# Sums of squares kept by quarter of the columns in the norms of a recurrent decoder's mixers

## What was changed

The sums of squares of a head are written by quarter of the columns: quarter q goes to row q of the head's block of 32 partitions, in 136 columns, with four accumulating matmuls that each place one row. The l2 norm puts queries and keys side by side (272 columns). Root and reciprocal then work on 136 columns (272 in the l2 norm) in place of 544, and a spread of one half is two matmuls of 136 columns per head in place of one of 272. In retention's norm DVE no longer takes forget-gate tiles between the steps of the chain; it takes them after the norm's sample states. The constants lose the matrix `spr`, and `sel` gets ones in two more blocks.

```diff
-                    for h in range(2):
+                    for q in range(4):
                         for i in range(H):
-                            mm = pe.matmul(B[32 * i:32 * i + 32, h, 0:HALF], hot[:, j, :], sq[i][:, h * HALF:(h + 1) * HALF],
-                                           start=first, stop=last, skip_group_check=True)
+                            mm = pe.matmul(B[32 * i:32 * i + 32, 0, j * QUARTER:(j + 1) * QUARTER], quarter_row(q),
+                                           sq[i][:, q * QUARTER:(q + 1) * QUARTER], start=q == 0, stop=q == 3,
+                                           skip_group_check=True)
...
                     for i in range(H):
                         acquire(i)
-                        pe.matmul(B[:, i, 0:HALF], spr[32 * i:32 * i + 32, j, :],
-                                  RWO[32 * i:32 * i + 32, half * HALF:(half + 1) * HALF], start=True, stop=True
-                                  ).then_inc(full[i], 1)
+                    for q in range(2):
+                        for i in range(H):
+                            mm = pe.matmul(B[:, i, q * QUARTER:(q + 1) * QUARTER], sel[32 * i:32 * i + 32, 2 * half + q, :],
+                                           RWO[32 * i:32 * i + 32, j * QUARTER:(j + 1) * QUARTER], start=True, stop=True)
+                            if q:
+                                mm.then_inc(full[i], 1)
...
-                def rows_of():
+                def rows_of(width):
                     k.next(sig("root_ready"))
                     release(0, 1)
-                    k.link(dve.reciprocal(RWO[:, :], RWO[:, :]))
+                    k.link(dve.reciprocal(RWO[:, 0:width], RWO[:, 0:width]))
                     say("rows_ready")
...
                             release(b, b + 1)
-                            fill(1, limit)
...
-                    fill(SUMS_FILL[n], limit)
-                    rows_of()
-                    fill(ROOT_FILL[n], limit)
+                    later = 0 if n == 1 else 1
+                    fill(later * SUMS_FILL[n], limit)
+                    rows_of(QUARTER)
+                    fill(later * ROOT_FILL[n], limit)
...
-                        fill(2, limit)
+                        fill(later * 2, limit)
                     low_part(z, 1)
-                    fill(1, limit)
+                    fill(later, limit)
                     for half in range(2):
                         sample_states(n, half)
-                        fill(4, limit)
+                        fill(later * 4, limit)
...
-                def root(rows, scale, sums):
+                def root(width, scale, sums):
                     early_table()
                     k.next(sig(sums))
-                    f(halves(rows), B[:, 0:2, 0:HALF], ACT.Sqrt, scale=scale, bias=epsc).then_inc(sig("root_ready"), 1)
+                    f(RWO[:, 0:width], B[:, 0, 0:width], ACT.Sqrt, scale=scale, bias=epsc).then_inc(sig("root_ready"), 1)
```

More of the change, by code:

```diff
@@ L72 @@
 C_SPR = C_SEL + H * P
-C_JOIN = C_SPR + 2 * P
+C_JOIN = C_SPR
 C_ONE = C_JOIN + 16
@@ L117, in constants @@
         c[:, C_HOT + 32 * j + j] = 1
-        c[j::32, C_SPR + j * P:C_SPR + (j + 1) * P] = 1
     for h in range(H):
@@ L122, in constants @@
             c[32 * k + h, C_KIND + k] = 1
-        for p0 in (0, 32):
+        for p0 in (0, 32, 64, 96):
             c[p0 + h, C_SEL + h * P:C_SEL + (h + 1) * P] = 1
@@ L408, in trunk @@
     by_head, by_kind = C[:, C_HEAD:C_KIND], C[:, C_KIND:C_KIND + 3]
-    spr = C[:, C_SPR:C_SPR + 2 * P].rearrange("p (i j) -> p i j", i=2)
     pick_seq = ident.rearrange("p (h b t) -> p h b t", h=H, b=NS)
@@ L1767, in _ @@
                     elif n == 11:
-                        rows_of()
+                        rows_of(2 * QUARTER)
                         k.next(full[3])
@@ L2541, in _ @@
                     elif n == 10:
-                        root(RWO[:, :], 1.0, "sums_done")
+                        root(2 * QUARTER, 1.0, "sums_done")
                 fill(4, RG_END)
@@ L2668, in out_norm @@
                     fill(SUMS_FILL[n], limit)
-                    root(RWO[:, :], 1.0 / P, "sums_done")
+                    root(QUARTER, 1.0 / P, "sums_done")
                     fill(ROOT_FILL[n], limit)
```

## The computation

```python
def _rmsnorm(x, g):
    xf = x.astype(jnp.float32)
    y = xf * lax.rsqrt(jnp.mean(xf * xf, axis=-1, keepdims=True) + EPS)
    return (y * g.astype(jnp.float32)).astype(x.dtype)

def _l2norm(x):
    return x * lax.rsqrt(jnp.sum(x * x, axis=-1, keepdims=True) + EPS)
...
    mu = jnp.mean(o_b, axis=-1, keepdims=True)
    var = jnp.mean(jnp.square(o_b - mu), axis=-1, keepdims=True)
    o_b = (o_b - mu) * lax.rsqrt(var + EPS) * jax.nn.silu(
        cols['ret_g'].astype(f32).reshape(B, L, N_HEADS, HEAD_V))
...
    f_gate = jax.nn.sigmoid(z_f) + lb_h * jax.nn.sigmoid(-z_f)
    log_f = jnp.log(jnp.maximum(f_gate, F_TINY))
    k_c = (1.0 - lb_h) * jax.nn.sigmoid(-z_f)
```

## Baseline

| what | value |
| --- | --- |
| median of three runs | 2589.89 us (2588.99 to 2590.53) |
| profiled execution, its span in the trace | 2589.36 us, 2587.6 us |
| TensorE matmul busy, mean granted clock | 2451.4 us (95%), 0.971 of full |
| DVE, ScalarE, GpSimd busy | 46%, 27%, 54% |
| reciprocals of 128 x 544 in the mixer norms (L1710) | 8, 28.4 us in all |
| TensorE's first spread matmul (L1112) waits for the rows to be ready (L1522) | 13.8 us in 4 waits, longest 5.2 |
| the same wait, HGRN2's norm, each layer | 1.6 us |
| L1112 waits for a bank to be released (L1517) | 8.6 us in 4 waits, all but 0.1 us in the l2 norms |
| the sample-state matmuls (L1180) wait for a bank | 5.5 us in 4 waits, longest 2.6 |
| DVE idle between the last forget-gate tile and the next branch, layer 0 | 43.1 us |

### Profiler output for the unedited kernel

How to read it: one execution, slowest core, us unless ns; L and a number is a source line. 1 busy time by engine, 2 the same in 40 slices (tenths; PEclk the granted TensorE clock), 3 DMA queues, 4 the chain that set the end, 5 groups by cost and what they waited for, 6 DMA issues and landing times. The chain is left out here.

```text
span 2587.6 us, 48727 instructions
## 1 busy us (share of the span) xinstructions
PE 2451.4 (95%) x19926; PEld 2342.9 (91%) x19926; DVE 1194.9 (46%) x1875; ACT 697.1 (27%) x1318; POOL 1408.7 (54%) x1140
## 2 busy tenths in 40 slices
PE   5989999989999999999989899999899998999998
PEld 4879898979998989999978799889799998999998
DVE  4654424241643566346356634241518434761652
ACT  3431222121012145135134222220210211550540
POOL 2552434557556845755855432356575577457565
PEclk8999999999999999999999899999999999999999
DMA  8730112322412723333365201142133242223322
GB/s 325 259 112 25 34 42 78 99 66 83 126 50 74 250 92 103 93 96 107 86 229 188 77 30 33 44 124 71 62 111 86 66 130 89 82 88 100 102 88 83
DMA packets 167053, 263.99 MB, mean 102 GB/s; under 512 B 14128, under 2 KB 83376, under 8 KB 165040
## 3 DMA queue, kind: packets, MB, share of 16 engines
q1 hardware_dynamic: 166832, 260.88, 31.7%
HBM read 239.65 MB, written 21.17 MB: 101 GB/s over the span
## 5 line engine op out<-in xcount | busy, mean ns | idle before, releaser
L960 PE MATMUL gemm_psum<-h_hi_lo,w_hi_lo 128*128 128x272 f32 x8352 | 1166.9, 297 | 29.2 <-DVE h_hi_lo L1568 25.2
L960 PEld LDWEIGHTS gemm_psum<-h_hi_lo,w_hi_lo 128*128 128x128 f32 x8352 | 1098.7, 194 | 74.3 <-issue 69.5
L637 POOL TENSOR_TENSOR w_hi_lo<-w_raw,consts 128x512 fp32r<-128x512 f32 (+1 forms) x476 | 514.6, 1081 | 846.8 <-PE gemm_psum L960 781.8
L628 POOL TENSOR_TENSOR w_hi_lo<-w_raw,w_hi_lo 128x512 fp32r<-128x512 f32 x546 | 736.2, 1349 | 187.9 <-ACT w_hi_lo L2363 150.6
L2363 ACT ACTIVATE tiles<-gemm_psum 128x544 f32<-128x544 f32 (+2 forms) x264 | 137.7, 525 | 687.0 <-PE gemm_psum L960 596.9
L960 PE MATMUL gemm_psum<-ffn_hi_lo,w_hi_lo 128*128 128x272 f32 x2112 | 265.6, 288 | 0.0
L960 PEld LDWEIGHTS gemm_psum<-ffn_hi_lo,w_hi_lo 128*128 128x128 f32 x2112 | 264.7, 188 | 0.8 <-POOL w_hi_lo L628 0.8
L990 PE MATMUL gemm_psum<-h_sums_hi_lo,w_hi_lo 128*128 128x272 f32 x1824 | 247.9, 288 | 0.0
L990 PEld LDWEIGHTS gemm_psum<-h_sums_hi_lo,w_hi_lo 128*128 128x128 f32 x1824 | 236.4, 188 | 0.0
L990 PE MATMUL gemm_psum<-h_hi_lo,w_hi_lo 128*128 128x272 f32 x1368 | 190.9, 289 | 0.0
L990 PEld LDWEIGHTS gemm_psum<-h_hi_lo,w_hi_lo 128*128 128x128 f32 x1368 | 179.2, 188 | 0.3
(11 more groups left out here) (271 smaller groups left out, 2596.6 us busy)
## 6 DMA issues: line engine op xcount, KB each, us to landing
tiles<-in_w_ada SPq DMA_DIRECT2D x64, 512.0 KB, 4.4
w_raw<-in_w_merge SPq DMA_DIRECT2D x96, 256.0 KB, 2.6
w_raw<-in_w_gu SPq DMA_DIRECT2D x96, 256.0 KB, 2.8
tiles<-in_w_gu SPq DMA_DIRECT2D x80, 256.0 KB, 3.0
w_raw<-in_w_first SPq DMA_DIRECT2D x68, 256.0 KB, 4.8
w_raw<-in_w_ret SPq DMA_DIRECT2D x64, 256.0 KB, 2.7
w_raw<-in_w_hg SPq DMA_DIRECT2D x64, 256.0 KB, 2.7
w_raw<-in_w_dn SPq DMA_DIRECT2D x64, 256.0 KB, 2.6
```

What stands on the lines that cost most here:

```text
L628: eng.tensor_tensor(lo_of(n), src, hi_of(n).bitcast(F32), ALU.subtract).then_inc(ready[n % SLOTS], 1)
L637: pool.tensor_tensor(hi_of(n), src, ones[:, 0:1].broadcast_to([P, words]), ALU.mult).then_inc(hi_done[n % SLOTS], 1)
L960: mm = pe.matmul(GP[:, 2 * SIDE[tile] + h, 0:HALF], whl[:, n % SLOTS, a, j * P:(j + 1) * P], rhs[:, b, step, h * HALF:(h + 1) * HALF], sta ...
```

## A guess before measuring

TensorE, busy 95% of the span, sets the time. Some 25 us of waits and slow matmuls in the norms should go, less 8 us for narrow matmuls: net 17 us, so 2573 us, range 2563 to 2583.

## Timing with the edit

Run time went down by 1.0%.

The changed kernel takes 2561.13 us (median of three, 2561.08 to 2565.85) against 2589.89 us: ratio 0.9896, 95% interval 0.9881 to 0.9912, so 28.8 us less.

The account below looks back on a forecast made before the run.

Parts of the forecast that it names:

- the mechanism that was forecast: Norms: TensorE's waits for DVE, and the slow matmuls behind them, go; some 25 us over two layers.
- the first failed term: All norms: narrow matmuls cost 0.3 us more for each of 20 spreads, 0.2 for each of 10 sums, 8 us.
- the strongest way to the other side: Narrow matmuls bound by weight loads: 1 us more per spread and sum, 30 us, time 2595 us; slower given 0.04.
- the second failed term: HGRN2's norm: its wait of 1.6 us per layer goes, being less than the 2.6 us saved on its reciprocal.
- Retention's norm, the third: Retention's norm: waits for DVE and slow matmuls behind them go, about 10.8 us per layer.
- The four parts: Retention's norm, per layer: row wait 5.2, slow matmuls 1.5, wait before sample states 2.6, slow matmuls there 1.5 us.
- What was forecast at nothing: Gated-delta and l2 norms: no wait for their rows, so shorter roots pay nothing; forget-gate tiles have room later.
- the sum of the prediction: Whole kernel: some 25 us saved in the norms of two layers, less 8 us for narrow matmuls, net 17 us.

## Review

### Why the prediction was right and wrong

Main cause. DVE held TensorE up in retention's norm: it took a forget-gate tile (three operations, 3.5 us) before the reciprocal of the row sums and another, for which it first waited 4.05 us for ScalarE, before it emptied the banks that the next matmuls needed. HGRN2's norm had the other wait for its row sums, 1.65 us behind a reciprocal of 3.55 us; on 136 columns it takes 1.00, and the wait is gone. With the forget-gate tiles moved alone the kernel took 2575.77 us, 13.9 less than the 2589.66 of the kernel before beside it; with sums, roots and spreads by quarter alone 2575.71, also 13.9 less; with both 28.8 less. In the trace the two retention norms give 18.9 us of the 28.3, and HGRN2's two norms, with the matmuls behind them, 8.1. This is the mechanism that was forecast, with the lower clock as part of it; the direction was right, and the time, 2561.13 us, lies under the forecast 2573 and just under its range of 2563 to 2583. Three sizes were off, two of them so that the forecast came out too long.

The cost of the narrow matmuls, the first failed term. Twice as many matmuls of half the width were put at 8 us in all (0.3 us more for each spread, 0.2 for each sum), and in the norms they cost nothing. A sum of 32 narrow records takes 1.13 us where 16 wide ones took 1.12, and a spread of one half 0.75 us for 0.74. The term was taken from a spread of 1.29 us that stood behind a wait of 5.25 us, in a stretch whose granted clock is 0.50; undisturbed it takes 0.74. With the spreads cut in two alone, roots and everything else as before, the kernel took 2589.29 us, ratio 1.0002. So the strongest way to the other side that was named, weight loads that bind and 2595 us, is not there in the changed kernel. One reading stays open: with spreads and sums both cut, beside roots as wide as before, the median was 2599.03 us, 9.4 more, though its traced execution took 2587.14. The longer executions have a lower mean granted clock (0.962 to 0.967, for 0.973 in the traced one). Where a trace shows such a loss it lies in the gated delta stage of layer 1, and there it also stands in the kernel with the forget-gate tiles moved alone, whose matmuls are all as wide as before.

HGRN2's norm, the second failed term. It was counted at its wait alone, 1.6 us a layer, and gave 3.6 us in the norm and about 0.5 behind it. The same prediction had added the slow matmuls to retention's wait and left them out here, although twelve weight matmuls behind this wait took 2.64 us instead of 1.77 and the spread after them 1.29. With only this norm's reciprocal made wide again in the changed kernel the time rose from 2561.13 to 2569.0 us, or 3.9 us a layer for a wait of 1.64 us. In its trace 3.0 of these lie in the norm and behind it: besides the wait it is the second set of sample-state matmuls, 0.9 us dearer at a lower clock, and not the matmuls right behind the wait.

Retention's norm, the third, came out smaller: forecast at 10.8 us a layer, it gave 9.4. The four parts came as summed: waits of 5.25 and 2.56 us and 1.3 to 1.5 us of slow matmuls behind each, with 0.5 us more from the first spread itself. About 2 us went back. TensorE now meets the second set of sample-state matmuls earlier than DVE, which updates one head in about 1 us, has freed their banks: they take 3.03 us for 1.45, and the second spread waits 0.38 us for a bank.

What was forecast at nothing stayed near it: the gated delta and l2 norms had no wait for their rows, and the stages outside retention's and HGRN2's norms give about 1.3 us in all, from parts of up to 2.3 us either up or down that were not traced to a cause. The forget-gate tiles cost TensorE nothing where they are now: it runs weight matmuls without a break behind the norm, and DVE is through with the tiles of layer 0 at 590.75, where it ended the last one at 594.9 before and then stood idle for 43.1 us.

With these three terms at their measured size the sum of the prediction is 25 + 4.9 (HGRN2) - 2.7 (retention) - 0 = 27 us, of the 28.8 measured.

### What to carry to other kernels

Price a wait of TensorE by the stretch up to where the matmuls are back at full rate, not by the idle time: here 1.65 us of idle cost about 4 by the measured times, and 1.5 to 3.6 within the norm in the traces. Take the duration of a disputed operation from a row at the clock at which it will run. And when an engine is idle more than half of the time, look at what it has queued ahead of the one operation that others wait for; a reorder alone was worth as much here as the smaller arithmetic.

### What the runs showed of the hardware

The cost of short waits is not the same in all executions. In the gated delta stage of layer 1 a wait of 1.75 us was followed by about 15 us at a granted clock of 0.50 in two traces (16 matmuls of 64 columns in 3.51 us), one with the norms' matmuls cut in two and one with them as wide as before, and in a third, again with them cut in two, by 3 to 4 us of it (the same 16 in 1.90 us). The wait of 1.65 us in HGRN2's norm was followed by twelve weight matmuls in 2.64 us in layer 0 of the kernel before and in 1.77 us in layer 1 of the kernel with the forget-gate tiles moved alone, whose norm there took 21.57 us, 1.5 over the changed kernel's. One kernel took from 2587.14 to 2608.15 us in ten executions, at a mean granted clock of 0.973 in the shortest and 0.962 in the longest. My estimate from these figures: 20 us at 0.50 in place of 10 at 1.00 lower the mean over 2600 us by 0.004, and that is about the step from the executions near 2589 us to those near 2599, so the clock alone can account for it. The Trainium skill ("TensorE: Matmul & The Clock Gate", Part 1) says that the number of matmuls that a kernel runs at the lower clock when it starts differs from run to run. The times and mean clocks of one kernel differ from run to run here too, but the traces show the lower stretches in the middle of the kernel. So a difference of 10 us in this kernel is not by itself the price of an edit; the place in the trace has to be found.

A reciprocal on DVE costs by its columns: 3.55 us for 544, 1.85 for 272 and 1.00 for 136 on 128 partitions, and 0.99 for 136 on 32 partitions.
